# Stick-breaking scores as two products of rounded parts, with the pair's slabs half a slab sooner

## The chip, the cores and the metric

One core of one Trainium2 chip runs the whole program in a single launch. The metric is the device time of that launch in microseconds (us). The kernel before has a median of 1616.56 us over three runs (1614.28 to 1618.91). Engines: PE is TensorE, ACT is ScalarE, DVE is VectorE, POOL is GpSimd, SP issues the transfers.

## The reference

The reference is a first block of two layers (a gMLP and Fourier mixer, then window attention) and a second block. In the second block 528 positions (16 meta tokens and 512 of the sequence) go through one projection `xn @ w_in` and then through two mixers: a state-space scan (SSD) and the "last attention", stick-breaking attention with 16 heads of 64. Then come an output projection, a feed-forward block and a norm. Only the last attention changes:

```python
def stick_breaking_attention(q, k, v):           # 16 heads of 64
    scale = 1.0 / math.sqrt(D)
    def block(args):                             # 128 queries at a time
        i, qi = args
        valid = (key_pos[None, :] < q_pos[:, None]) & (key_pos[None, :] >= pad)
        zlog = jnp.einsum('bqhd,bkhd->bhqk', qi, kp) * scale
        log_beta = jax.nn.log_sigmoid(zlog)
        log_keep = jnp.where(valid, log_beta - zlog, 0.0)
        after = lax.cumsum(log_keep, axis=3, reverse=True) - log_keep
        w = jnp.where(valid, jnp.exp(log_beta + after), 0.0)
        return jnp.einsum('bhqk,bkhd->bqhd', w, vp)
```

## The kernel before, in words

**Slabs.** Every large weight matrix is streamed as slabs of 128 columns. SP loads a slab to `raw`; POOL splits it (`split`, L767) in two halves of two instructions each into a rounded part `w_hi` and the rest `w_lo`, both of type fp32r; PE multiplies hi by hi, lo by hi and hi by lo (`products`, L2304). There are two slots for split slabs, so POOL starts on a slab when PE is done with the one two before it. A slab of the projection is eight chunks (`slab_chunk`) of six matmuls of 264 columns, and goes to one place in PSUM, `gemm_ps[0]`, which ACT must evacuate (`take`, L1279) before the next slab's first chunk.

**Pairs, units and steps.** The 16 heads are 8 pairs. A pair needs three slabs, of q, k and v. It has nine units: unit 0 is the 16 meta queries of both heads; units 1 to 8 are the four blocks of 128 queries for the first and the second head in turn, with 144, 144, 272, 272, 400, 400, 528 and 528 keys. An iteration (`sb_iteration` on each engine) holds two pairs in 18 steps; there are four, the first and the last written out by themselves. I number the steps of a pair 0 to 8 below; steps 9 to 17 of an iteration repeat them for the other pair. In step u each engine works in this fixed order:

- PE (L2900): one chunk of a coming slab; the scores of unit u+1 (`sb_scores`, L2846); the other chunks that `SB_CHUNKS` gives this step; in steps 1 and 10 the transposes of v; the transposes of the weights of unit u-1, which wait for ACT's exponential of them; the outputs of unit u-2 (even units alone, with the unit before).
- DVE (L2115): the copy of the outputs of unit u-3; for unit u-1 the running sum from the last key to the first (the scan, L2147) and a subtraction (L2150); for unit u+1 mask, positive part and negative part (`sb_start`, L2100).
- ACT (L1355): the copies of the transposed weights of unit u-2 (L1364, L1366); the exponential of unit u-1 (L1387); a `take`, where `SB_TAKE` has one in this step; the two logarithm passes of unit u+1 (`sb_logs`, L1346).

While a pair's units go through steps 0 to 8, the chunks beside them are those of the next pair's slabs. q is taken in step 4, k in step 7, v in step 9 (step 0 of the next pair). POOL goes through the slabs in order (L860); before the slab of q it waits until DVE has finished unit 7 of the pair before, and between slabs it gathers squares for later norms. In the last iteration's second pair PE has early products of the output projection beside the units instead of chunks.

**The scores.** q is scaled and written by two ACT instructions of 64 rows each, so that each head has its 64 rows in a copy whose other 64 rows are zero; k and v are one copy each. A score is then one fp32 matmul of 128 rows: weights q, moving k. The trace shows each fp32 matmul as two records.

**Ahead of the pairs.** The last SSD chunk takes pair 0's q and k between its own exponentials (`chunk`, L1305, L1316 to L1324).

Of the kernel before, what the change touches and what calls it, by code (L numbers as in the profile page):

```python
# [153 lines left out]
def two_blocks(nc, x, c, ctx, c_ctx, norm_g, ada_w, ada_b, w_in_ab, v_norm_g, spatial_w, spatial_b,  # L154
# [5 lines left out]
    with stack:  # L160
# [44 lines left out]
        def plan(*items, start=None):  # L205
# [90 lines left out]
        mix_n, = plan(("mix_n", [P, 40]), start=ssd_odd + 4 * size([P, T2]))  # L296
# [3 lines left out]
        q_even, ks = plan(("q_even", [P, 2, T2]), ("ks", [P, 2, T2]), start=ssd_odd)  # L300
        vs, = plan(("vs", [P, 2, T2]), start=ssd_odd + sum(
            size(shape) for shape in ([P, 2, T2], [P, 3, T2], [P, KC, T2], [P, 2, T2], [P, T2])))
        v_sb, sb_relu, sb_neg, sb_sum, sb_wT = plan(
            ("v_sb", [P, 2, NT, P]), ("sb_relu", [P, SB_BUFS, T2]), ("sb_neg", [P, SB_BUFS, T2]),
            ("sb_sum", [P, SB_BUFS, T2]), ("sb_wT", [P, SB_BUFS, NT, P]), start=mixer)
# [39 lines left out]
        def sem(name):  # L345
# [415 lines left out]
        def _(pool):  # L761
# [97 lines left out]

            for g in range(-2, 24):  # L860
                if g <= 0:
                    pool.wait_ge(s["ssd_operands"], (g0 + 3 + g - g0z - 3) // 2 + 1)
# [3 lines left out]
                slab((g0 + 3 + g) // 2, (g0 + 3 + g) % 2, True)  # L866
                if g == 0:
# [8 lines left out]
                if g >= 4 and g % 3 == 1:  # L876
                    ysb_square(g // 3 - 1)
# [24 lines left out]
        def _(act):  # L902
# [2213 lines left out]
```

## Time and profile before

| | us |
|---|---|
| median of three runs | 1616.56 |
| the profiled execution | 1612.91 |
| its span, first to last instruction | 1611.1 |
| PE busy in the span | 1546.4 (96%) |
| DVE, POOL, ACT busy | 1024.8, 885.3, 507.3 |
| the last attention's steps, about | 851 to 1133 of the span |
| one pair there, from window to window | 33.0 to 34.4 |

A pair's window in this stage has PE busy for some 31 to 32 of 33 to 34 us, DVE for 25 to 28, ACT for some 19 and POOL for 14 to 28. A busy PE is counted from modelled ends of pipelined matmuls, so the start-to-start times of its records say more than their lengths. An engine's idle time stands in brackets with what ended it.

### The profile page before, as it was taken

The numbers are of one execution on the slowest core, as the hardware profiler recorded it, in microseconds if no ns is written. First come the engines' busy times: TensorE is split into PE (matmuls) and PEld (weight loads), VectorE is DVE, ScalarE is ACT, GpSimd is POOL, SyncE is SP. The second block draws the span as 40 slices with busy tenths as digits, with TensorE's granted clock in tenths as the row PEclk, the third lists the DMA queues.
The fourth block names the chain that finished last, engine by engine and source line by source line (L and its number), as shares of the span: only waits on it lengthen the run. The fifth ranks groups of instructions, "written<-read, shape, count | busy, mean of one in ns | idle before, by whom it ended". The sixth has DMA issues, their size and how long they took to land.

```text
span 1611.1 us, 28791 instructions
## 1 busy us (share of the span) xinstructions
PE 1546.4 (96%) x10686; PEld 1352.3 (84%) x10686; DVE 1024.8 (64%) x1602; ACT 507.3 (31%) x1047; POOL 885.3 (55%) x830
## 2 busy tenths in 40 slices
PE   5999999999999999999988999998999999999998
PEld 4888877897888888999987888887998998988886
DVE  4499847469828876865767878875336666565002
ACT  4311012131137763333345555554214110111001
POOL 1455431567684408663428744344572777777981
PEclk9999999999999999999999999999999999999999
DMA  9437421323210002232111111112131333333331
GB/s 320 125 118 210 156 72 53 92 66 92 79 52 2 23 6 79 79 92 65 41 40 50 43 53 53 39 44 62 53 92 40 91 91 91 91 94 111 121 118 52
DMA packets 188971, 131.11 MB, mean 81 GB/s; under 512 B 5279, under 2 KB 171711, under 8 KB 188751
## 3 DMA queue, kind: packets, MB, share of 16 engines
q1 hardware_dynamic: 188878, 129.82, 26.5%
q8 instruction: 65, 1.06, 0.3%
q14 instruction: 28, 0.22, 0.0%
HBM read 127.71 MB, written 2.10 MB: 81 GB/s over the span
## 4 chain that ended last, share of the span: by engine, by line
PE 87%; DVE 7%; ACT 3%; issue 2%; DMA 1%; SPq 0%; DVEq 0%; ACTq 0%
PE ps L2316 20%; PE ps L2317 19%; PE ps L2319 19%; PE ps L3048 3%; PE ps L3047 3%; PE ps L3046 3%; PE ps L2640 2%; PE ps L2664 2%; PE ps L2961 2%; DVE sb_sum L2147 2%; PE ps L2627 1%; DMA ada_first<-in_ada_w 1%; DVE op_lo L1538 1%; PE ps L2869 1%; PE ps L2937 1%
## 5 line engine op out<-in xcount | busy, mean ns | idle before, releaser
L773 POOL TENSOR_SCALAR w_hi<-raw 128x512 fp32r<-128x512 f32 x322 | 244.4, 759 | 600.3 <-PE ps L2319 229.2
L775 POOL TENSOR_TENSOR w_lo<-raw,w_hi 128x512 fp32r<-128x512 f32 x322 | 462.2, 1435 | 26.8
L2316 PE MATMUL ps<-xn_hi,w_hi 128*128 128x264 f32 (+1 forms) x800 | 234.2, 313 | 8.5 <-ACT q_even L1285 3.3
L2316 PE MATMUL ps<-op_hi,w_hi 128*128 128x512 f32 x608 | 215.6, 355 | 1.6 <-DVE op_lo L1538 1.4
L2317 PE MATMUL ps<-xn_lo,w_hi 128*128 128x264 f32 (+1 forms) x800 | 212.7, 286 | 0.0
L2317 PE MATMUL ps<-op_lo,w_hi 128*128 128x512 f32 x608 | 204.9, 354 | 0.0
L2319 PE MATMUL ps<-op_hi,w_lo 128*128 128x512 f32 x608 | 177.9, 352 | 0.0
L2316 PEld LDWEIGHTS ps<-xn_hi,w_hi 128*128 128x128 f32 x800 | 152.1, 190 | 21.9 <-issue 13.5
L2316 PE MATMUL ps<-u_hi,w_hi 128*128 128x258 f32 (+1 forms) x528 | 162.1, 321 | 0.9 <-DVE u_lo L2208 0.4
L2319 PE MATMUL ps<-xn_hi,w_lo 128*128 128x264 f32 (+1 forms) x800 | 162.9, 285 | 0.0
L2317 PE MATMUL ps<-u_lo,w_hi 128*128 128x258 f32 (+1 forms) x528 | 162.0, 320 | 0.0
L2317 PEld LDWEIGHTS ps<-xn_lo,w_hi 128*128 128x128 f32 x800 | 152.4, 190 | 6.0 <-issue 3.3
L2316 PEld LDWEIGHTS ps<-op_hi,w_hi 128*128 128x128 f32 x608 | 114.1, 188 | 34.7 <-issue 4.4
L2319 PE MATMUL ps<-u_hi,w_lo 128*128 128x258 f32 (+1 forms) x528 | 140.0, 319 | 0.0
L2317 PEld LDWEIGHTS ps<-op_lo,w_hi 128*128 128x128 f32 x608 | 114.3, 188 | 17.2
L2319 PEld LDWEIGHTS ps<-xn_hi,w_lo 128*128 128x128 f32 x800 | 125.2, 190 | 0.0
L1624 DVE SCALAR_TENSOR_TENSOR ada_acc<-ada_ring,cond,ada_acc 128x512 f32 (+1 forms) x112 | 107.7, 1028 | 1.8 <-DVE ada_acc L1624 1.4
L2316 PEld LDWEIGHTS ps<-u_hi,w_hi 128*128 128x128 f32 x528 | 99.9, 189 | 9.3 <-issue 0.7
L2317 PEld LDWEIGHTS ps<-u_lo,w_hi 128*128 128x128 f32 x528 | 99.6, 189 | 7.9
L2319 PEld LDWEIGHTS ps<-op_hi,w_lo 128*128 128x128 f32 x608 | 99.0, 188 | 7.3
L2319 PEld LDWEIGHTS ps<-u_hi,w_lo 128*128 128x128 f32 x528 | 87.3, 188 | 7.7
L2147 DVE TENSOR_TENSOR_SCAN sb_sum<-sb_relu,sb_neg 128x144 f32<-128x144 f32 (+4 forms) x72 | 77.3, 1074 | 0.1
(458 smaller groups left out, 3211.2 us busy)
## 6 DMA issues: line engine op xcount, KB each, us to landing
raw<-in_w_in SPq DMA_DIRECT2D x45, 512.0 KB, 3.6
raw<-in_w_up SPq DMA_DIRECT2D x44, 512.0 KB, 3.7
ada_ring<-in_ada_w SPq DMA_DIRECT2D x14, 1024.0 KB, 5.3
raw<-in_w_down SPq DMA_DIRECT2D x22, 512.0 KB, 3.2
raw<-in_w_in_ab SPq DMA_DIRECT2D x20, 512.0 KB, 5.5
raw<-in_w_in_c SPq DMA_DIRECT2D x20, 512.0 KB, 3.7
ada_first<-in_ada_w SPq DMA_DIRECT2D x4, 2048.0 KB, 16.4
raw<-in_w_out SPq DMA_DIRECT2D x16, 512.0 KB, 3.8
```

Source lines behind the costliest of these rows:

```text
L773: steps(nc.gpsimd.tensor_scalar(hi, r, 1.0, 0.0, ALU.mult, ALU.add))
L775: nc.gpsimd.tensor_tensor(lo, r, hi.bitcast(F32), ALU.subtract)\
L1624: steps(nc.vector.scalar_tensor_tensor(acc(c_), w[:, k, :], by, acc(c_), ALU.mult, ALU.add))
L2147: steps(nc.vector.tensor_tensor_scan(total[:, nk - 1::-1], relu[:, nk - 1::-1], neg[:, nk - 1::-1], 0.0, ALU.add, ALU.add))
L2316: mm(o[:, 512 * b:512 * b + n], w_h[:, k, :], hi[:, k0 + k, c0:c0 + n], start=a, stop=False)
L2317: mm(o[:, 512 * b:512 * b + n], w_h[:, k, :], lo[:, k0 + k, c0:c0 + n], start=False, stop=False)
L2319: ins = mm(o[:, 512 * b:512 * b + n], w_l[:, k, :], hi[:, k0 + k, c0:c0 + n], start=False, stop=z)
L2640: ins = nc.tensor.transpose(bank(0, 2)[:, b * P:(b + 1) * P], p_sb[:, u % ATT_BUFS, 1 + b * P:1 + (b + 1) * P], ident[:, :])
L2664: ins = mm(att_out(st)[HEAD * par:HEAD * par + HEAD, :], v_st[:, g % 2, tiles[b], :], pT[:, (2 * st + par) % PT_BUFS, b * P:(b + 1) * P], ...
L3046: mm(o, f_hi[:, k, tok], w_h[:, half], start=(k == 0), stop=False)
L3047: mm(o, f_hi[:, k, tok], w_l[:, half], start=False, stop=False)
L3048: return mm(o, f_lo[:, k, tok], w_h[:, half], start=False, stop=(k == FC - 1))
```

## The change

- The scores become two fp32r products. q of a head is rounded (`take_hi`) and its low part, what the rounding left, is put into the head's other 64 rows; `k1` has the rounded k in both halves of the rows, `k2` the low part of k in the head's own half and zeros in the other. `scored` adds q·`k1` and q·`k2`, so that high·high, low·high and high·low are summed. Unit 0 uses the same two products in fp32.
- Each slab of q, k or v is now evacuated by one ACT instruction into `staged_sb`. `take_hi`, which stands behind `sb_logs` in ACT's step, makes the rounded copies from there: two of 64 rows for q, four for k. POOL makes the low parts (`low_parts`): two subtractions of 64 rows each for q and for k. A take of k waits for q's low parts, a take of v for k's; the scores wait for all of them.
- The running sums are written over the positive parts (`sb_sum = sb_relu`); the wait that this needs moves from the scan to `sb_start`.
- `SB_CHUNKS` is new; in a steady pair it gives steps 0 to 8 the chunks 2, 0, 4, 4, 3, 3, 2, 3, 3 instead of 4, 0, 3, 3, 2, 3, 3, 2, 4. q is taken in step 3 instead of 4, k in step 6 instead of 7; v stays. Iterations begin two chunks before the end of a slab instead of four.
- POOL's order: q's low parts behind the split of the pair's slab of v, k's low parts ahead of the split of the next slab of q, and the squares of outputs one slab later.

```diff
-        SB_CHUNKS = {0: 4, 2: 3, 3: 3, 4: 2, 5: 3, 6: 3, 7: 2, 8: 4, 9: 4,
-                     11: 3, 12: 3, 13: 2, 14: 3, 15: 3, 16: 2, 17: 4}
-        SB_TAKE = {0: (0, 2, -1), 4: (1, 0, 0), 7: (1, 1, 1), 9: (1, 2, 2), 13: (0, 0, 3), 16: (0, 1, 4)}
+        SB_CHUNKS = {0: 2, 2: 4, 3: 4, 4: 3, 5: 3, 6: 2, 7: 3, 8: 3, 9: 2,
+                     11: 4, 12: 4, 13: 3, 14: 3, 15: 2, 16: 3, 17: 3}
+        SB_TAKE = {0: (0, 2, -1), 3: (1, 0, 0), 6: (1, 1, 1), 9: (1, 2, 2), 12: (0, 0, 3), 15: (0, 1, 4)}
...
+            def low_parts(pair, kind, splits):
+                m = pair % 2
+                pool.wait_ge(s["split"], splits)
+                pool.wait_ge(s["sb_hi"], 3 * pair + kind + 1)
+                for half in range(2):
+                    h = head_rows(half)
+                    if kind == 0:
+                        staged(nc.gpsimd.tensor_tensor(qs[m][head_rows(1 - half), half, :], staged_sb[h, :],
+                                                       qs[m][h, half, :].bitcast(F32), ALU.subtract))
+                    else:
+                        staged(nc.gpsimd.tensor_tensor(k2[m][half][h, :], staged_sb[h, :],
+                                                       k1[m][h, half, :].bitcast(F32), ALU.subtract))
+                pool.sem_inc(s["sb_lo"], 1)
+
             for g in range(-2, 24):
+                if g % 3 == 0:
+                    low_parts(g // 3, 1, g0 + 3 + g)
...
                 slab((g0 + 3 + g) // 2, (g0 + 3 + g) % 2, True)
+                if g % 3 == 2 and (g + 1) // 3 < SB_PAIRS:
+                    low_parts((g + 1) // 3, 0, g0 + 4 + g)
...
-            def take(m, kind, done):
-                act.wait_ge(s["slab_done"], done)
-                if kind == 0:
-                    for half in range(2):
-                        h = slice(HEAD * half, HEAD * half + HEAD)
-                        ins = nc.scalar.activation(two(qs[m][h, half, :]), seg2(gemm_ps[0][h, :]), ACT.Copy,
-                                                   scale=ATT_SCALE)
-                else:
-                    ins = nc.scalar.copy(two((ks, vs)[kind - 1][:, m, :]), seg2(gemm_ps[0]))
-                ins.then_inc(s["sb_evac"], 1)
+            def take(m, kind, n, i=0):
+                act.wait_ge(s["slab_done"], g0 + n + 6 * i)
+                if kind:
+                    act.wait_ge(s["sb_lo"], (n - 1) // 3 * 2 + kind + 4 * i)
+                nc.scalar.activation(two(staged_sb[:, :]), seg2(gemm_ps[0]), ACT.Copy,
+                                     scale=1.0 if kind else ATT_SCALE).then_inc(s["sb_evac"], 1)
+
+            def take_hi(m, kind, n, i=0):
+                if kind == 2:
+                    return
+                act.wait_ge(s["sb_evac"], n + 6 * i)
+                for half in range(2):
+                    h = head_rows(half)
+                    ins = nc.scalar.copy((k1 if kind else qs)[m][h, half, :], staged_sb[h, :])
+                ins.then_inc(s["sb_hi"], 1)
+                if kind == 1:
                     for half in range(2):
+                        ins = nc.scalar.copy(k1[m][head_rows(1 - half), half, :], staged_sb[head_rows(half), :])
+                    ins.then_inc(s["sb_hi"], 1)
...
                     if sb_scored(u + 1, last):
                         sb_logs(i, u + 1)
+                    if u in SB_TAKE and (u <= len(SBU) or not last):
+                        m, kind, g = SB_TAKE[u]
+                        take_hi(m, kind, 3 + g + 1, i)
...
-                pe.wait_ge(s["sb_evac"], 3 * m + 2 + 6 * i)
+                pe.wait_ge(s["sb_hi"], 3 * m + 3 + 6 * i)
+                pe.wait_ge(s["sb_lo"], 2 * m + 2 + 4 * i)
...
+                def scored(o, q_u, head, c0, c1, dt=F32R):
+                    mm(o, q_u.bitcast(dt), k1[m % 2][:, head, c0:c1].bitcast(dt), start=True, stop=False)
+                    return mm(o, q_u.bitcast(dt), k2[m % 2][head][:, c0:c1].bitcast(dt), start=False, stop=True)
```

## Rows read from the trace of the kernel before

**Rows 1.** The page: the chain that ended last, share of the span by engine.

```profile
PE 87%; DVE 7%; ACT 3%; issue 2%; DMA 1%; SPq 0%; DVEq 0%; ACTq 0%
```

**Rows 2.** Window of a pair: stretch, us; busy PE, PEld, DVE, ACT, POOL; clock; DMA.

```profile
1058.70:1091.70 33.00, 31.26 (x261) 27.17 (x259) 25.25 (x52) 17.97 (x48) 14.25 (x14) 1.00 0.17 49
```

**Rows 3.** Timeline of PE, one pair: start us, length us, instruction, [idle before, releaser].

```profile
1074.83 0.88 PE L2961 MATMUL ps<-sb_wT,v_sb 128*64 128x128 f32 x12
...
1076.62 1.10 PE L2872 MATMUL ps<-ks,q_even 128*128 128x512 f32 x2
...
1077.69 0.28 PE L2317 MATMUL ps<-xn_lo,w_hi 128*128 128x264 f32 x1
...
1078.30 0.60 PE L2937 MATMUL ps<-ident,sb_sum 128*16 128x128 f32 x4
1079.24 0.36 PE L2316 MATMUL ps<-xn_hi,w_hi 128*128 128x264 f32 x1 [0.34 <-ACT ks L1288]
...
1086.08 0.28 PE L2316 MATMUL ps<-xn_hi,w_hi 128*128 128x264 f32 x1
...
1086.82 0.29 PE L2316 MATMUL ps<-xn_hi,w_hi 128*128 128x264 f32 x1
...
1088.19 0.71 PE L2937 MATMUL ps<-ident,sb_sum 128*16 128x128 f32 x5 [0.49 <-ACT sb_sum L1387]
```

**Rows 4.** Timeline of PE in the window attention: its fp32r products.

```profile
560.45 0.34 PE L2618 MATMUL ps<-k_st,q_st 128*128 128x384 f32 x1
560.62 0.22 PE L2621 MATMUL ps<-masks,ident_r 128*128 128x128 f32 x1
560.68 0.27 PE L2625 MATMUL ps<-masks,ident_r 128*128 128x128 f32 x1
```

**Rows 5.** Groups of ACT instructions by shape: count, busy us, mean ns.

```profile
L1285 ACT ACTIVATE q_even<-ps 64x528 f32<-64x528 f32 x8 | 4.8, 604 | 3.0 <-PE ps L2319 3.0
...
L1295 ACT COPY q_odd<-zeros 64x528 f32<-64x528 f32 x2 | 1.3, 629 | 1.4 <-DVE xbc L2078 1.4
```

**Rows 6.** Timeline of ACT in steps 6 and 7 of a pair.

```profile
1075.54 0.65 ACT L1353 ACTIVATE sb_neg<-sb_neg 128x528 f32<-128x528 f32 x1
...
1076.23 0.46 ACT L1366 COPY sb_wT<-ps 128x384 f32<-128x384 f32 x1
1077.59 0.54 ACT L1387 ACTIVATE sb_sum<-sb_sum 128x400 f32<-128x400 f32 x1 [0.89 <-DVE sb_sum L2150]
```

**Rows 7.** Timeline of DVE in steps 7, 8 and the next.

```profile
1076.98 0.57 DVE L2150 TENSOR_TENSOR sb_sum<-ps,sb_sum 128x400 f32<-128x400 f32 x1
...
1077.76 0.30 DVE L2107 TENSOR_TENSOR ps<-ps,before 128x128 f32<-128x128 f32 x1 [0.21 <-PE ps L2872]
...
1078.84 0.70 DVE L2112 SCALAR_TENSOR_TENSOR sb_neg<-sb_relu,ps 128x528 f32<-128x528 f32 x1
1079.46 1.25 DVE L2147 TENSOR_TENSOR_SCAN sb_sum<-sb_relu,sb_neg 128x528 f32<-128x528 f32 x1
...
1084.40 0.29 DVE L2138 COPY ysb<-ps 128x128 f32<-128x128 f32 x1 [2.46 <-PE ps L2961]
1084.61 2.12 DVE L2147 TENSOR_TENSOR_SCAN sb_sum<-sb_relu,sb_neg 128x528 f32<-128x528 f32 x1
```

**Rows 8.** Timeline of POOL beside the last row of rows 7.

```profile
1084.32 1.29 POOL L775 TENSOR_TENSOR w_lo<-raw,w_hi 128x512 fp32r<-128x512 f32 x1
```

**Rows 9.** Groups of POOL instructions by shape: a subtraction of 64 rows.

```profile
L800 POOL TENSOR_TENSOR q_st<-q_t,q_st 64x512 fp32r<-64x512 f32 x16 | 20.9, 1306 | 1.3
```

**Rows 10.** Timeline of ACT at the end of the SSD.

```profile
838.16 0.60 ACT L1288 COPY ks<-ps 128x528 f32<-128x528 f32 x1 [1.16 <-PE ps L2319]
840.29 0.23 ACT L1326 ACTIVATE dec<-acs 128x32 f32<-128x32 f32 x1 [1.53 <-DVEq L2060]
```

**Rows 11.** Windows around an idle PE: columns as in rows 2.

```profile
827.30:829.70 2.40, 0.06 (x2) 0.07 (x1) 2.31 (x4) 2.19 (x4) 0.00 (x0) 1.00 0.54 145
830.40:833.80 3.40, 3.40 (x18) 3.40 (x18) 0.37 (x1) 0.00 (x0) 0.00 (x0) 0.50 0.00 0
```

More of the change, by code:

```diff
@@ L294, in two_blocks @@
                                 start=ssd_odd + size([P, 2, T2]))
-        mix_n, = plan(("mix_n", [P, 40]), start=ssd_odd + 4 * size([P, T2]))
         assert size([P, XC, P]) + size([P, D]) <= size([P, 2, T2]) + size([P, 3, T2])
         xst, xdt = (xst, xst_odd), (xdt, xdt_odd)
[L300 to L303, printed above, removed]
+        q_even, k1_even, k2_even0 = plan(("q_even", [P, 2, T2], F32R), ("k1_even", [P, 2, T2], F32R),
+                                         ("k2_even0", [P, T2], F32R), start=ssd_odd)
+        staged_sb, k2_even1 = plan(("staged_sb", [P, T2]), ("k2_even1", [P, T2], F32R), start=ssd_odd + sum(
+            size(shape) for shape in ([P, 2, T2], [P, 3, T2], [P, KC, T2], [P, 3, T2])))
+        v_sb, sb_relu, sb_neg, k1_odd, k2_odd0, sb_wT, q_odd, k2_odd1, mix_n = plan(
             ("v_sb", [P, 2, NT, P]), ("sb_relu", [P, SB_BUFS, T2]), ("sb_neg", [P, SB_BUFS, T2]),
-            ("sb_sum", [P, SB_BUFS, T2]), ("sb_wT", [P, SB_BUFS, NT, P]), start=mixer)
-        q_odd, = plan(("q_odd", [P, 2, T2]), start=mixer + sum(
-            size(shape) for shape in ([P, 2, NT, P], [P, SB_BUFS, T2], [P, SB_BUFS, T2], [P, SB_BUFS, T2], [P, SB_BUFS, NT, P])))
+            ("k1_odd", [P, 2, T2], F32R), ("k2_odd0", [P, T2], F32R), ("sb_wT", [P, SB_BUFS, NT, P]),
+            ("q_odd", [P, 2, T2], F32R), ("k2_odd1", [P, T2], F32R), ("mix_n", [P, 40]), start=mixer)
+        assert 38144 + size([P, 40]) <= ssd_odd - mixer
+        sb_sum = sb_relu
         qs = (q_even, q_odd)
+        k1 = (k1_even, k1_odd)
+        k2 = ((k2_even0, k2_even1), (k2_odd0, k2_odd1))
         sq2, hp2 = plan(("sq2", [P, 3, T2]), ("hp2", [P, 3, T2]), start=mixer + size([P, KC, T2]))
@@ L875, in _ @@
                         gated_square(k)
-                if g >= 4 and g % 3 == 1:
+                if g >= 5 and g % 3 == 2:
                     ysb_square(g // 3 - 1)
@@ L1319, in chunk @@
                         clear_other(0)
-                        take(0, 0, g0 + 1)
+                        take(0, 0, 1)
+                        take_hi(0, 0, 1)
                 if more:
@@ L1323, in chunk @@
                 else:
-                    take(0, 1, g0 + 2)
+                    take(0, 1, 2)
+                    take_hi(0, 1, 2)
                 act.wait_ge(s["dec_in"], j + 1 + 2 * i)
@@ L1389, in sb_iteration @@
                         m, kind, g = SB_TAKE[u]
-                        take(m, kind, g0 + 3 + g + 1 + 6 * i)
+                        take(m, kind, 3 + g + 1, i)
                     if sb_scored(u + 1, last):
                         sb_logs(i, u + 1)
+                    if u in SB_TAKE and (u <= len(SBU) or not last):
+                        m, kind, g = SB_TAKE[u]
+                        take_hi(m, kind, 3 + g + 1, i)
             g0m = SLAB0["wo_2"]
@@ L2106, in sb_start @@
                 dve.wait_ge(s["sb_scores"], SBN * i + u + 1)
+                sb_wait(dve, "sb_wt", SBN, i, u - SB_BUFS + 1)
                 steps(nc.vector.tensor_tensor(own, own, mask[0:nq, :], ALU.add))
@@ L2863, in sb_scores @@
                     for half in range(2):
-                        ins = mm(z_ps[32 * half:32 * half + 32, 0:META], qs[m % 2][:, half, 0:32],
-                                 ks[:, m % 2, 0:META], start=True, stop=True)
+                        ins = scored(z_ps[32 * half:32 * half + 32, 0:META], qs[m % 2][:, half, 0:32], half, 0, META, F32)
                 else:
@@ L2868, in sb_scores @@
                     if SB_BANKS[u % SBN][1] == 1:
-                        ins = mm(z_ps[:, 0:nk], q_u, ks[:, m % 2, 0:nk], start=True, stop=True)
+                        ins = scored(z_ps[:, 0:nk], q_u, par, 0, nk)
                     else:
-                        mm(z_ps[:, S - META:S], q_u, ks[:, m % 2, 0:META], start=True, stop=True)
-                        ins = mm(z_ps[:, S:S + blk * P], q_u, ks[:, m % 2, META:nk], start=True, stop=True)
+                        scored(z_ps[:, S - META:S], q_u, par, 0, META)
+                        ins = scored(z_ps[:, S:S + blk * P], q_u, par, META, nk)
                 ins.then_inc(s["sb_scores"], 1)
@@ L2901, in sb_iteration @@
                 first = isinstance(i, int) and i == 0
-                chunk = 0 if first else -4
+                chunk = 0 if first else -2
                 for u in range(sb_steps(last)):
```

11 lines of the change are left out of this document (6 added, 5 removed).

## The prediction

> **What bounds the kernel now.** I read the page first: PE holds 87% of the chain that ended last [rows 1]. That suggests that time taken off PE comes off the program, but it is a mean over stages, so I then took the windows of the last attention, one pair each. There PE is busy 31.3 of 33.0 us and DVE 25.3 [rows 2]: PE leads, and DVE is close enough to take over in single steps. So the stage has to be followed step by step, on the timelines of PE, ACT and DVE, asking at each step which arrival PE waits for. In the pair shown two PE waits stand out. Before 1079.24 it waits for the take of k, and before the transposes at 1088.19 for ACT's exponential of the largest unit, although four chunks stand ahead of them [rows 3]. The second wait is a chain: DVE's copy of outputs could not begin before PE's outputs were done (2.46 us idle), then came the scan with 2.12 us, the subtraction, ACT's exponential, and only then PE [rows 3, 7]. Nothing that shortens PE's own work shortens that chain.
>
> **The change part by part, for a steady pair.**
>
> *Scores.* The fp32 matmul of 512 columns starts at 1076.62; the second matmul of the chunk behind it starts at 1077.69, and a chunk's matmuls are 0.74/6 = 0.12 us apart (1086.08 to 1086.82), so the scores took 0.95 us, 1.86 ns a column [rows 3]. In fp32r 384 columns take 0.17 us and 128 take 0.06, 0.44 ns a column [rows 4]. Two products are 0.88, four times 0.44 would be 1.76; I take 0.85 ns saved per column, as overheads stay. That is 0.23, 0.34 and 0.435 us for 272, 400 and 512 columns. For 144 columns I take nothing: two products at the 0.12 us spacing of a chunk's matmuls are 0.24, what four passes of 0.06 cost too. Twice the sum, for two heads: −2.0 us a pair (bounds: 0 if every product were held to the old rate, −2.3 with 144 columns counted). Unit 0 doubles its four fp32 matmuls: +0.2, between 0 and 4 × 0.12.
>
> *Chunks.* In step 0 of the next pair two chunks stand where four did. PE already waited 0.49 us there [rows 3], and the end of that step is set by the DVE chain above, so the two chunks leave a longer wait behind, and 2 × 0.74 = 1.5 us of PE work goes to steps 2 to 8: +1.5 (0 if those steps waited anyway).
>
> *Takes.* k's take now falls into step 6, where the outputs of unit 4 and the transposes cover it. Before, the transposes began at 1078.30, four at 0.11 us, and the next chunk came at 1079.24: 0.45 us goes. q's take is one instruction of 0.60 us instead of two of 0.604 [rows 5], but in step 3 no outputs cover it: no change, ±0.3.
>
> *Copies of the high parts.* This is the step I weigh most. In step 6 ACT has logarithm passes of unit 7, then the new `take_hi` of k, and behind it, in step 7, the copies of transposed weights and the exponential of unit 6, for which PE's transposes wait. Four copies of 64 rows cost 4 × 0.60 to 0.63 us [rows 5], 2.45 us. Now: the second logarithm pass ends at 1076.19, the weight copies at 1076.69, and the exponential could start 0.89 us before DVE let it, ending at 1078.13; PE's transposes began at 1078.30 [rows 3, 6]. So the slack is 0.89 us on ACT and 0.17 on PE. After the change DVE no longer sits in front (it waits for less, since step 6 of PE is shorter), and ACT sets the time: from the end of DVE's `sb_start` of unit 7, 1.33 for the two logarithm passes of 0.65, 2.45 for the copies, 0.6 for the weight copies, 0.54 for the exponential, 4.95 us with the gaps. PE's step 7 begins at the same moment within 0.2 us: after unit 5's subtraction DVE needs 1.78 us for that `sb_start` (one such runs from 1077.76 to 1079.54) [rows 7], while ACT and PE need 0.54 for the exponential, 0.44 for four transposes and 0.88 for the outputs of unit 4 [rows 3, 6]. Its work ahead of the transposes is three chunks and the scores of unit 8, 2.2 + 0.66 = 2.85 us. PE stands still for 4.95 − 2.85 = 2.1 us. Bounds: 0, if DVE ran far ahead, and 2.45. Queued behind the transposes are the outputs, the next chunks and scores. q's two copies (1.2 us) stand in step 3 and fall before an exponential that PE reaches after three chunks; I give them nothing (bound 0.7).
>
> *Low parts.* POOL gets four subtractions of 64 rows, 1.306 us at 512 columns [rows 9], 1.35 at 528: 5.4 us a pair, which its 14.25 of 33 us [rows 2] can hold. k's come after the first two copies: 1.33 + 1.25 + 2.75 = 5.3 us after the same `sb_start`; the scores of the next pair's unit 0 come in step 8 behind a chunk, at 4.95 + 0.44 + 0.74 = 6.1. They are hidden, but only because PE is held up already; without that hold they would be late by 1.4 us themselves. The other price is paid by DVE. A 528-key scan took 1.25 us at 1079.46 and 2.12 at 1084.61, under a POOL subtraction from 1084.32 to 1085.61 [rows 7, 8]. q's low parts and the squares behind them now fall on the scans of units 4 and 5, where DVE sets the pace: two scans, about 0.45 us each, +0.9 (bounds 0 and 2 × 0.87).
> The longer scan overlapped the POOL subtraction for 1.00 us and was 0.87 us longer [rows 7, 8]. The Trainium skill gives a rule for it ("SBUF — State Buffer", section "Who interferes with whom"): a VectorE instruction with two SBUF inputs shares a port with GpSimd, and whichever is second is fully blocked. By that rule a scan loses up to a whole subtraction, so the term would be up to 2.6 instead of 0.9 and the sum as much larger; the trace agrees with blocking, 0.87 us lost of 1.00 shared.
>
> *The sum in place.* The moved wait is for transposes that PE has issued before the scores that `sb_start` waits for too; the scan keeps its two inputs and its width. Nothing, either way.
>
> *Sum of a pair:* −2.0 + 0.2 + 1.5 − 0.45 + 2.1 + 0.9 = +2.25 us. Seven pairs carry the next pair's slabs: +15.8.
>
> *Ends.* The last pair has no chunks and no takes ahead of q and k: −2.0 + 0.2 = −1.8. At the SSD's end ACT gets four copies between 838.76 and 840.29, where it was idle 1.53 us [rows 10]: 2.45 − 1.53 = +0.9 on the exponentials that DVE waits for. In the first pair POOL still has gates and squares of the SSD, and k's low parts come later than above: +1 (0 to 3). Together +0.1.
>
> Total +15.9 on the profiled execution's 1612.9 (span 1611.1 and 1.8 around it): 1628.8. That execution lies 3.7 us under the median of the runs, so a median would be near 1632; I forecast 1630.
>
> **The rivals.**
>
> *The clock falls in the new waits* (slower still). The one stretch where PE was idle for over 2 us near here, 827.3 to 829.7, was followed by 3.4 us at a granted clock of 0.50, the lower of the two levels, 1.2 GHz, while the pair's windows ran at 1.00 [rows 2, 11]. A wait of 2.1 us in each pair could bring that; 3.4 us at half speed loses 1.7 us of PE work. Seven times: +12, so 1642; against it speaks that PE's other work lies close around the wait.
>
> *PE's saving arrives* (faster). If ACT's copies are hidden, because DVE runs ahead far enough that ACT starts them 2 us earlier, and POOL's subtractions hit no critical scan, a pair is −2.0 + 0.2 + 1.5 − 0.45 = −0.75, in all −7 us: 1606 to 1609; if the moved chunks cost nothing either, −2.25 a pair and −17: 1596 to 1600. For it: PE's 87% of the chain [rows 1]. Against it: ACT stood idle for only 0.89 us before it was needed again [rows 6], and DVE cannot start unit 7 before PE's scores of it. It decides at a delay of the exponential under about 0.6 us.
>
> *The parts cancel* (same). With half of the stall (1.0) and no blocked scans a pair is +0.25: 1615 to 1619.
>
> **How the numbers follow.** The forecast, one long wait in step 7 of each pair and a pair near 35.5 us: 0.55, and 1622 to 1637 by itself. The clock besides: 0.13. Cancelling: 0.15. Faster: 0.17. A difference within 0.3%, about 4.9 us, can't be told from none. So faster 0.17, same 0.15, slower 0.68, and the range is 1608 to 1642: it takes in the milder faster case and the clock.
>
> **What would show it.** Right: in the profile after, PE idle by 1.5 to 2.5 us before the transposes of unit 6 in each pair, ended by ACT's L1387, and just before it four ACT copies of 64x528 in a row; score matmuls of 512 columns some 0.22 us apart; windows of a pair at 35 to 36 us; PE idle about 1.7 us before the transposes of unit 8. Wrong: pairs of 33 us or less, PE waiting for nothing in step 7, or the scores held by POOL's low parts instead (then the place is step 8 and not step 7). If the scores are not near half their length, the first term fails and the time is higher still.

## The result and the profile after

The changed kernel takes 1633.0 us (median of 4 runs, 1631.6 to 1634.2) against 1615.5 before (four runs; 1616.56 was the median of the first three): ratio 1.0104, 95% interval 1.0086 to 1.0123, slower. The profiled execution is 18.7 us longer in its span (1629.8 against 1611.1).

PE's share of the chain that ended last fell from 87% [rows 1] to 81%, and what it lost went to DVE, ACT and POOL:

```profile
PE 81%; DVE 9%; ACT 4%; issue 2%; POOL 2%; DMA 1%; SPq 0%; DVEq 0%; ACTq 0%; POOLq 0%
```

The seven pairs of the last attention that carry the next pair's slabs, cut where v's transposes begin, are the table to work with. Columns as in [rows 2]; first three of the pairs before (fifth to seventh), then all seven after. Within a row: the stretch, its length, then the busy time (with the number of instructions) of PE, PEld, DVE, ACT and POOL, the clock and the DMA columns:

```profile
988.40:1021.60 33.20, 31.73 (x264) 27.63 (x263) 26.03 (x52) 19.43 (x51) 14.22 (x15) 1.00 0.17 48
1021.60:1055.70 34.10, 31.78 (x264) 27.69 (x263) 27.46 (x56) 18.74 (x50) 14.71 (x15) 1.00 0.16 46
1055.70:1089.00 33.30, 31.71 (x265) 27.68 (x263) 25.49 (x52) 18.19 (x49) 14.35 (x15) 1.00 0.17 48
```

```profile
853.00:891.10 38.10, 30.58 (x246) 27.67 (x247) 27.44 (x53) 21.23 (x54) 34.70 (x28) 0.96 0.16 42
891.10:929.50 38.40, 31.76 (x269) 28.72 (x268) 27.31 (x54) 21.68 (x55) 33.15 (x28) 0.96 0.16 43
929.50:966.00 36.50, 31.91 (x269) 28.47 (x269) 25.57 (x54) 22.34 (x56) 22.93 (x22) 0.95 0.17 44
966.00:1002.80 36.80, 31.84 (x268) 28.58 (x267) 25.96 (x55) 21.50 (x55) 20.91 (x18) 0.95 0.16 44
1002.80:1037.80 35.00, 30.45 (x269) 27.38 (x268) 25.38 (x54) 22.29 (x56) 20.78 (x19) 1.00 0.17 45
1037.80:1074.90 37.10, 32.01 (x270) 28.89 (x269) 26.27 (x55) 21.62 (x55) 21.15 (x19) 0.95 0.16 43
1074.90:1109.70 34.80, 30.29 (x268) 27.29 (x266) 25.08 (x53) 20.86 (x53) 20.81 (x19) 1.00 0.16 46
```

Two things are to be seen. In the fifth and the seventh pair, where the clock is full, PE's busy time fell by 1.35 us (31.72 to 30.37) and the pair still grew by 1.65 (33.25 to 34.9): PE is now idle for 4.5 us a pair, where it was for 1.5. The second, third, fourth and sixth pair have a clock of 0.95 or 0.96, which before only the first had: a stretch of 3.4 us at half speed in each. From start to start of v's transposes the seven are 256.7 us against 236.6, +20.1; before them +0.6, after them −2.0.

PE's timeline after, in the fifth pair; columns as in [rows 3]. The first chunk of k's slab, behind the take of q; the transposes of unit 5; the scores of unit 8, with the chunk behind them; then the transposes of unit 6, the scores of the next unit 0 and the transposes of unit 8. Ahead of them, for the first of these, the same place in the fifth pair before:

```profile
1000.38 0.39 PE L2316 MATMUL ps<-xn_hi,w_hi 128*128 128x264 f32 x1 [0.28 <-ACT q_odd L1285]
```

```profile
1012.94 0.39 PE L2357 MATMUL ps<-xn_hi,w_hi 128*128 128x264 f32 x1 [0.48 <-ACT staged_sb L1311]
...
1022.86 0.60 PE L2984 MATMUL ps<-ident,sb_relu 128*16 128x128 f32 x4 [0.63 <-ACT sb_relu L1426]
...
1025.17 0.48 PE L2906 MATMUL ps<-k_even,q_even 128*128 128x512 f32 x1
1025.49 0.40 PE L2907 MATMUL ps<-k_even,q_even 128*128 128x512 f32 x1
1025.73 0.28 PE L2357 MATMUL ps<-xn_hi,w_hi 128*128 128x264 f32 x1
...
1028.88 0.60 PE L2984 MATMUL ps<-ident,sb_relu 128*16 128x128 f32 x4 [1.52 <-ACT sb_relu L1426]
...
1030.40 0.22 PE L2906 MATMUL ps<-k_odd,q_odd 128*32 128x16 f32 x3 [0.18 <-POOLq L880]
...
1037.10 0.71 PE L2984 MATMUL ps<-ident,sb_relu 128*16 128x128 f32 x5 [1.28 <-ACT sb_relu L1426]
```

The 512-column scores take 0.56 us (1025.17 to 1025.73), where [rows 3] had 0.95. The wait ahead of unit 6's transposes is 1.52 us, where there was none; the one ahead of unit 8's is 1.28, where there was 0.49 [rows 3] and, in the fifth pair, 0.55. Ahead of unit 5's transposes there are 0.63 us, where there was no wait either. Only k's take has become free: PE waited 0.25 us for it in the fifth pair before.

ACT ahead of unit 6's exponential, which answers to [rows 6]: the four copies of k, then the weights' copies, and the exponential without any idle time in front of it, where it had 0.89 us:

```profile
1025.19 1.26 ACT L1321 CAST k_odd<-staged_sb 64x528 fp32r<-64x528 f32 x2
1026.47 1.28 ACT L1325 CAST k_odd<-staged_sb 64x528 fp32r<-64x528 f32 x2
...
1027.81 0.46 ACT L1405 COPY sb_wT<-ps 128x384 f32<-128x384 f32 x1
1028.29 0.54 ACT L1426 ACTIVATE sb_relu<-sb_relu 128x400 f32<-128x400 f32 x1
```

DVE in steps 6, 7 and the last [rows 7]: two scans of 400 keys (units 5 and 6), and the chain of unit 8, with the copy of outputs still in front:

```profile
1020.23 1.40 DVE L2188 TENSOR_TENSOR_SCAN sb_relu<-sb_relu,sb_neg 128x400 f32<-128x400 f32 x1
...
1024.63 0.98 DVE L2188 TENSOR_TENSOR_SCAN sb_relu<-sb_relu,sb_neg 128x400 f32<-128x400 f32 x1
...
1034.09 0.29 DVE L2181 COPY ysb<-ps 128x128 f32 x1 [2.77 <-PE ps L3008]
1034.33 1.30 DVE L2188 TENSOR_TENSOR_SCAN sb_relu<-sb_relu,sb_neg 128x528 f32<-128x528 f32 x1
```

The scan of unit 8 took 2.02 to 2.23 us in all seven pairs before, beside a subtraction of POOL's split as in [rows 7, 8]; after, it takes 1.25 to 1.50 in six of them (2.30 in the second).

POOL beside them [rows 8]: the squares lie on the first scan, k's low parts end at 1030.21, and the scores that need them start 0.19 us later:

```profile
1019.71 1.07 POOL L855 TENSOR_TENSOR mix_sq<-ysb 128x528 f32<-128x528 f32 x1 [0.18 <-POOL q_odd L875]
1020.86 1.89 POOL L856 TENSOR_TENSOR mix_sq<-mix_sq 128x528 f32<-128x528 f32 x1
1026.59 3.62 POOL L878 TENSOR_TENSOR k_odd<-staged_sb,k_odd 64x528 fp32r<-64x528 f32 x2 [3.85 <-ACT k_odd L1321]
```

In the first two pairs, where POOL has more squares ahead of k's low parts, the same scores wait 1.52 and 1.19 us; the second, where the low parts end at 919.48:

```profile
919.64 0.30 PE L2906 MATMUL ps<-k_even,q_even 128*32 128x16 f32 x4 [1.19 <-issue]
```

Windows where the clock falls, as in [rows 11]: around the end of the third pair, with its wait for unit 8 in it, and just behind:

```profile
963.60:967.20 3.60, 1.50 (x13) 1.21 (x12) 3.38 (x9) 2.36 (x7) 3.19 (x4) 1.00 0.54 146
...
967.40:970.70 3.30, 3.21 (x24) 2.77 (x25) 1.87 (x6) 0.73 (x3) 0.81 (x1) 0.50 0.30 68
```

### The profile page after: what moved, and what is told of

Read it like the earlier page. It is cut to its first block, busy times and chain, and to the rows that moved or that the text cites. A ratio compares the mean times of both kernels' runs of the same rounds, so it can differ in the third digit from the quotient of the medians.

```text
span 1629.8 us, 29046 instructions
## 1 busy us (share of the span) xinstructions
PE 1538.7 (94%) x10718; PEld 1353.8 (83%) x10718; DVE 1020.1 (63%) x1602; ACT 530.2 (33%) x1087; POOL 938.4 (58%) x862
## 4 chain that ended last, share of the span: by engine, by line
PE 81%; DVE 9%; ACT 4%; issue 2%; POOL 2%; DMA 1%; SPq 0%; DVEq 0%; ACTq 0%; POOLq 0%
PE ps L2357 19%; PE ps L2358 18%; PE ps L2360 18%; PE ps L3094 3%; PE ps L3093 3%; PE ps L3095 3%; PE ps L2681 2%; PE ps L2705 2%; DVE sb_relu L2188 2%; PE ps L3008 1%; PE ps L2668 1%; DVE op_lo L1580 1%; DMA ada_first<-in_ada_w 1%; PE ps L2659 1%; PE ps L2984 1%
## 5 line engine op out<-in xcount | busy, mean ns | idle before, releaser
L2357 PE MATMUL ps<-xn_hi,w_hi 128*128 128x264 f32 (+1 forms) x800 | 221.8, 297 | 8.9 <-ACT staged_sb L1311 6.9
L2357 PEld LDWEIGHTS ps<-op_hi,w_hi 128*128 128x128 f32 x608 | 114.1, 188 | 34.5 <-issue 4.4
L2188 DVE TENSOR_TENSOR_SCAN sb_relu<-sb_relu,sb_neg 128x144 f32<-128x144 f32 (+4 forms) x72 | 70.7, 982 | 0.2 <-issue 0.2
## 6 DMA issues: line engine op xcount, KB each, us to landing
ada_first<-in_ada_w SPq DMA_DIRECT2D x4, 2048.0 KB, 15.9
```

Source lines behind the costliest of these rows:

```text
L2188: steps(nc.vector.tensor_tensor_scan(total[:, nk - 1::-1], relu[:, nk - 1::-1], neg[:, nk - 1::-1], 0.0, ALU.add, ALU.add))
L2357: mm(o[:, 512 * b:512 * b + n], w_h[:, k, :], hi[:, k0 + k, c0:c0 + n], start=a, stop=False)
```

## The experiments

All times are medians of 4 to 11 runs with a profile; ratios are against the kernel before on the same chip (1614.2 to 1615.7 us there). Totals mix the waits with the clock's falls, so each is read beside the fifth and seventh pair, which a fall seldom met. "Pair" below is those two, against 35.0 and 34.8 us in the changed kernel and 33.2 and 33.3 before.

**Scores at the old rate.**

```
-  mm(o, q_u.bitcast(dt), k1[m % 2][:, head, c0:c1].bitcast(dt), start=True, stop=False)
-  return mm(o, q_u.bitcast(dt), k2[m % 2][head][:, c0:c1].bitcast(dt), start=False, stop=True)
+  return mm(o, q_u.bitcast(F32), k1[m % 2][:, head, c0:c1].bitcast(F32), start=True, stop=True)
```

> The changed kernel with the scores of blocks 1 to 4 as one fp32 product of the stacked q with the rounded k (the low part of k is left out of the scores), nothing else. Times against the changed kernel's 1633.0 us. Forecast's theory (the two rounded products save about 2.0 us in each of eight pairs, and half or more of it is on the path): 12 to 16 us slower, 1645 to 1649. Rival A (the scores lie beside waits for other engines, so their rate doesn't reach the end): within 3 us, 1630 to 1636. Rival B (PE does the rounded products no faster in this place, two of them taking as long as one in fp32): faster or the same, at most 1633.

1631.7 us, ratio 1.0117 (1.0095 to 1.0139): no change that can be told from the changed kernel. The fifth and seventh pair:

```profile
1003.60:1039.20 35.60, 31.91 (x264) 27.72 (x263) 25.44 (x54) 22.41 (x56) 20.75 (x19) 1.00 0.16 44
...
1075.60:1111.30 35.70, 31.90 (x265) 27.71 (x263) 24.96 (x53) 21.07 (x54) 20.77 (x20) 1.00 0.15 45
```

The edit also leaves one fp32 product of two in unit 0's scores, which the expectation does not say. PE is busy for 1.5 us more in a pair, so the rounded products do save that; the pair grows by 0.75 us. Half of the saving had gone into waits. The other half does not show in the total: in the profiled execution only two of the seven pairs (the first and third) have a lower clock, where the changed kernel had five, and the seven together are 257.1 us against 256.7. My theory's 12 us was wrong, rival A's outcome right.

**Less added work on ACT, on POOL, on both.** The copies of the rounded k (first pair of lines), POOL's subtractions (second), with the remaining columns filled with zeros once before the stage. With the copies cut, the low part holds all of k in those columns; with both cut, their scores are left out:

```
-  ins = nc.scalar.copy(k1[m][head_rows(1 - half), half, :], staged_sb[head_rows(half), :])
+  ins = nc.scalar.copy(k1[m][head_rows(1 - half), half, 0:16], staged_sb[head_rows(half), 0:16])
...                          # the copies of k's own half: the same
-  staged(nc.gpsimd.tensor_tensor(k2[m][half][h, :], staged_sb[h, :],
+  staged(nc.gpsimd.tensor_tensor(k2[m][half][h, 0:16], staged_sb[h, 0:16],
...                          # q's low part: the same
```

> The changed kernel with ACT's four copies of the rounded k (two for its own half, two for the other) cut to the first 16 of 528 columns; the other columns of the rounded k are zero. ACT is then held about 0.7 us less for each of the four. Forecast's theory (ACT held by these copies keeps back the exponential of unit 6, and the PE waits ahead of its transposes): PE's idle time of about 1.45 us there goes in seven pairs, 8 to 11 us faster than 1633.0, so 1622 to 1625. Rival A (the clock that fell in new places is the loss, and the copies' wait only moves): within 3 us. Rival B (POOL's low parts are the main part): within 3 us here, and more in the next kernel.

> The changed kernel with POOL's four subtractions of a pair that make the low parts of q and k cut to the first 16 of 528 columns; the other columns of the low parts are zero. Waits and counts stay. Forecast's theory (POOL's port time slows the scans by 0.9 us in each of seven pairs): 5 to 8 us faster than 1633.0, so 1625 to 1628. Rival B (POOL's low parts are the main part of the loss, through the scans and through the scores that wait for them): 12 us faster or more, at most 1621. Rival A (clock): within 3 us.

> The two cuts together: ACT's copies of the rounded k and POOL's low parts all at 16 of 528 columns (the rest zero). Forecast's theory: the two terms add, 13 to 19 us faster than 1633.0, so 1614 to 1620; what is then left against the kernel before is the two chunks more in the last step of a pair (+1.5 each) and the scores (-2.0 each), together near nothing, so this should come out within 6 us of 1615.5. Rival (the terms hide one another, each wait lying beside the other): no more than 3 us beyond the faster of the two alone.

1632.3 (ratio 1.0123, 1.0107 to 1.0139), 1631.1 (1.0106, 1.0091 to 1.0122) and 1626.6 us (1.0079, 1.0056 to 1.0102): all three missed my numbers. The fifth pair of each, and for both cuts the seventh too:

```profile
1003.20:1037.00 33.80, 30.39 (x268) 27.33 (x268) 25.36 (x52) 20.65 (x56) 20.89 (x19) 1.00 0.17 47
```

```profile
1001.40:1036.20 34.80, 30.57 (x270) 27.36 (x269) 25.21 (x53) 22.36 (x56) 14.72 (x18) 1.00 0.17 45
```

```profile
1002.80:1036.10 33.30, 30.48 (x268) 27.28 (x266) 24.89 (x52) 20.64 (x56) 15.88 (x19) 1.00 0.17 47
...
1071.10:1104.10 33.00, 30.43 (x268) 27.31 (x268) 23.95 (x52) 19.29 (x54) 15.67 (x19) 1.00 0.17 49
```

There the terms are plain: ACT's copies 1.2 us, POOL's subtractions 0.2, both 1.75, which brings the pair back to the length before. They do not simply add: a wait that is removed is partly handed on while the other stands. The totals don't show it for two reasons. My zero fill is work itself: the stage began 4.0, 2.1 and 6.6 us later than in the changed kernel. And the clock still falls: with both cuts the first four pairs run at 0.90 to 0.97.

**The schedule by itself.** The kernel before with the changed plan of chunks and takes:

```
-  SB_CHUNKS = {0: 4, 2: 3, 3: 3, 4: 2, 5: 3, 6: 3, 7: 2, 8: 4, 9: 4, ...
+  SB_CHUNKS = {0: 2, 2: 4, 3: 4, 4: 3, 5: 3, 6: 2, 7: 3, 8: 3, 9: 2, ...
```

> The kernel before with only the changed schedule: the changed chunk counts per step, the changed steps in which q and k are taken, and the first chunk two instead of four ahead; scores, copies and buffers as before, nothing left out. Forecast's theory (+1.5 us a pair because two chunks left the last step and no longer cover its wait, -0.45 because k is taken sooner): +1.05 in each of seven pairs, 7 to 11 us over the kernel before's 1614 to 1615.5, so 1621 to 1626. Rival B (all of the loss comes from the work that was added on ACT and POOL, the schedule costs nothing): within 3 us of before.

1625.6 us, ratio 1.0065 (1.0050 to 1.0081), as forecast, and +1.25 us a pair (34.5 in the fifth and the seventh). With no added work on ACT or POOL, PE waits 1.07 to 1.24 us for unit 8 in the third to seventh pair. The fifth:

```profile
997.00:1031.50 34.50, 31.85 (x264) 27.68 (x262) 24.76 (x52) 19.52 (x51) 14.79 (x15) 1.00 0.16 46
```

But the wait for unit 8 is only half of it. In that pair it grew by 0.62 (from 0.55); the wait for k's take, 0.25, is gone; and the wait for q's take, still two instructions here and now in step 3, grew by 0.81 (from 0.28). That last part is not in the changed kernel in this size, where q's take is one instruction and PE waits 0.48.

```profile
1008.09 0.39 PE L2316 MATMUL ps<-xn_hi,w_hi 128*128 128x264 f32 x1 [1.09 <-ACT q_odd L1285]
...
1030.74 0.71 PE L2937 MATMUL ps<-ident,sb_sum 128*16 128x128 f32 x5 [1.17 <-ACT sb_sum L1387]
```

The wait for unit 8 grew by less than the 1.5 us of chunks that had left, because its chain became shorter. The scan now starts just ahead of POOL's subtraction instead of 0.29 us behind it [rows 7, 8]: it takes 1.25 us instead of 2.0 to 2.2, and the subtraction takes 2.28 instead of 1.29:

```profile
1028.02 1.25 DVE L2147 TENSOR_TENSOR_SCAN sb_sum<-sb_relu,sb_neg 128x528 f32<-128x528 f32 x1
```

```profile
1028.06 2.28 POOL L775 TENSOR_TENSOR w_lo<-raw,w_hi 128x512 fp32r<-128x512 f32 x1
```

**The two waits taken away one by one, no work left out.** First the wait for unit 8: in a pair's last step DVE copies unit 6's output out of PSUM behind unit 8's scan and subtraction.

```
+  late = u % len(SBU) == 0
+  if not late:
+      copy_out()
   if sb_live(i, u - 1):
       ...                      # scan, subtraction
+  if late:
+      copy_out()
```

> The changed kernel, but in the last step of a pair DVE makes the scan and the subtraction of unit 8 first and copies the output of unit 6 out of PSUM after them, so that the scan no longer stands behind PE's outputs. Nothing left out. Theory C (the runs so far: cutting ACT's copies or POOL's low parts alone took some 4 us from the stage's seven pairs, both together 12, so several short waits lie behind one another in each pair, and one removed is partly handed on): PE's 1.1 to 1.6 us ahead of the transposes of unit 8 goes, worth 0.6 to 0.9 us a pair, 4 to 8 us faster than 1633, so 1625 to 1629. Rival D (the wait is handed on whole, to the exponential or to the v product): within 3 us of 1633.

1624.7 us, ratio 1.0061 (1.0043 to 1.0079): 8 us faster, PE no longer waits there, and a pair is 1.0 us shorter (33.8 in the seventh). The profiled execution is the fastest of the five (1619.9; the others 1622.2 to 1627.8), so its clock is no measure of the others'. The fifth pair:

```profile
994.90:1028.90 34.00, 30.40 (x267) 27.38 (x268) 25.33 (x54) 22.31 (x56) 21.83 (x19) 1.00 0.13 35
```

Then the wait for unit 6: k's slab comes first, so that its four copies fall in the shorter steps 3 and 4; the copies are spread.

```
-  c0 = (OFF_Q, OFF_K, OFF_V)[j % 3] + (j // 3) * P
+  c0 = (OFF_K, OFF_Q, OFF_V)[j % 3] + (j // 3) * P
...
   take(m, kind, 3 + g + 1, i)
+  take_hi(m, kind, 3 + g + 1, i, 0)
   sb_logs(i, u + 1)
-  take_hi(m, kind, 3 + g + 1, i)
+  take_hi(m, kind, 3 + g + 1, i, 1)
+  ...                          # k's copies to the other half: one step later
```

> The changed kernel with the order of a pair's slabs turned from q, k, v to k, q, v, so that the four copies and two subtractions of k fall in steps 3 and 4, and only the two copies and two subtractions of q in step 6; the copy of the first half comes ahead of the logarithms and POOL starts on each half when its copy is done; the two copies to the other half come a step later. Nothing left out. Theory C: PE's 1.45 us ahead of the transposes of unit 6 goes without cutting any work; with less POOL time beside the scans of units 6 and 7, 5 to 9 us faster than 1633, so 1624 to 1628. Rival D (the copies only move to steps 3 and 4 and hold PE there as long): within 3 us of 1633. Rival A (the clock's falls decide): no change in the sum although PE's idle time falls.

1632.5 us, ratio 1.0110 (1.0092 to 1.0128): nothing. The last three of the pairs say why:

```profile
1003.40:1037.40 34.00, 30.52 (x268) 27.31 (x268) 25.39 (x52) 22.72 (x56) 20.90 (x19) 1.00 0.16 46
1037.40:1075.40 38.00, 33.06 (x269) 29.66 (x269) 27.26 (x56) 21.97 (x55) 21.79 (x19) 0.91 0.15 42
1075.40:1109.20 33.80, 30.47 (x269) 27.28 (x267) 24.56 (x52) 21.38 (x54) 20.71 (x19) 1.00 0.17 48
```

The fifth and seventh are 1.0 us shorter, as theory C has it. The sixth, with the wait for unit 8 (1.23 us) and one of 1.77 us ahead of unit 0's transposes close together, has twice as long at half clock (0.91 instead of 0.95) and is 0.9 us longer (38.0 against 37.1), the fourth 1.6. Rival A was right about this total.

> Both edits of the two kernels above, nothing left out. Theory C: both new waits of a pair go, and with them PE's idle time of about 4.5 us a pair falls to about 2.5; the scores' gain of some 1.5 to 2 us a pair is then at last on the path, 14 to 22 us faster than 1633, so 1611 to 1619: level with the kernel before or a little faster. Rival D: no more than 3 us beyond the better of the two alone. Rival A (the clock): idle time falls but the sum stays above 1624.

Both edits: 1614.5 us, ratio 0.9997 (0.9986 to 1.0007), 18.5 us faster than the changed kernel where the two alone gave 8.4 and 0.5. In the pairs they only add up, 1.9 us:

```profile
992.30:1025.40 33.10, 30.52 (x266) 27.35 (x266) 26.28 (x53) 22.70 (x56) 20.80 (x19) 1.00 0.17 48
...
1058.70:1091.60 32.90, 30.47 (x267) 27.36 (x267) 25.73 (x53) 21.46 (x54) 20.64 (x19) 1.00 0.18 49
```

The rest goes with the clock: of the third to seventh pair none has a fall any more, and the third, fourth and sixth are 3.4, 3.4 and 3.8 us shorter than in the changed kernel. What was left stood in the first two pairs, 36.8 and 36.6 us. PE waits 2.52 us ahead of the scores of unit 0 of the second pair (PE's row), and POOL squares gated rows ahead of q's low parts, so that these end at 882.90:

```profile
883.05 0.22 PE L2921 MATMUL ps<-k_odd,q_odd 128*32 128x16 f32 x3 [2.52 <-issue]
```

```profile
876.30 1.53 POOL L855 TENSOR_TENSOR mix_sq<-zs 128x528 f32<-128x528 f32 x1 [0.18 <-POOL mix_sq L853]
...
879.47 3.43 POOL L875 TENSOR_TENSOR q_odd<-staged_sb,q_odd 64x528 fp32r<-64x528 f32 x2 [0.24 <-POOL mix_sq L856]
```

**The squares behind the slabs.**

```
-  if g in (2, 3, 5, 6):
-      for k in (2 * (g - 2 - g // 4), 2 * (g - 2 - g // 4) + 1):
-          gated_square(k)
-  if g >= 5 and g % 3 == 2:
-      ysb_square(g // 3 - 1)
+  if 3 <= g <= 13 and g % 3 != 2:
+      gated_square(2 * (g // 3 - 1) + g % 3)
+  if g >= 6 and g % 3 == 0:
+      ysb_square(g // 3 - 2)
+  if g == 23:
+      ysb_square(6)
```

> The last kernel (k slab first, output of unit 6 copied out later) with POOL's squares moved off the low parts and the long scans: the gated rows' squares one at a time behind the first and second slab of pairs 1 to 4 instead of two at a time ahead of q's low part of the first two pairs, the squares of a pair's outputs behind the first slab of the next pair but one. Nothing left out. Theory C (the rounded scores' gain is on the path once no wait for POOL or ACT stands in its way): the waits of 2.5 and 2.2 us ahead of the scores of unit 0 in the first two pairs go, and about 0.3 us a pair ahead of the transposes of unit 5; 5 to 8 us faster than the last kernel's 1614.5, so 1606 to 1610. Rival D (POOL's work only meets other scans): within 3 us of 1614.5.

1608.4 us, ratio 0.9965 (0.9951 to 0.9978): faster than both kernels. The first two pairs:

```profile
852.50:886.80 34.30, 30.73 (x246) 27.75 (x246) 27.08 (x54) 21.48 (x53) 28.08 (x24) 0.95 0.12 32
886.80:920.00 33.20, 30.54 (x268) 27.38 (x268) 26.24 (x53) 22.00 (x55) 21.16 (x20) 1.00 0.18 49
```

**Two more edits on that version.** PE's scores ahead of a slab's first chunk, and the chunks spread 3, 3, 2, 4, 4 over steps 2 to 6.

```
+  ahead = j < chunks and chunk % KC == 0 and u % len(SBU) in (4, 7)
+  if ahead and j == 0 and sb_scored(u + 1, last):
+      sb_scores(i, u + 1)
...                          # and not again behind the chunk
```

> The kernel with the squares later, and in steps 4 and 7 PE's scores ahead of the first chunk of a slab, which waits for ACT to empty the product's bank. Nothing left out. Theory C: PE's 0.5 us ahead of the first chunk in step 4 and up to 0.4 us in step 7 are filled with scores: 0.5 to 0.9 us a pair, 4 to 6 us faster than the kernel without this edit. Rival: the scores then wait for their own bank, and nothing changes (within 2 us), or unit 5 starts sooner and only waits later.

```
-  SB_CHUNKS = {0: 2, 2: 4, 3: 4, 4: 3, 5: 3, 6: 2, ...
+  SB_CHUNKS = {0: 2, 2: 3, 3: 3, 4: 2, 5: 4, 6: 4, ...
```

> The kernel with the squares later, and 3, 3, 2, 4, 4 chunks instead of 4, 4, 3, 3, 2 in steps 2 to 6, with k taken in step 4: more of PE's work beside the chains of the longer units 4 and 5, less in steps 2 and 3. Nothing left out. Theory C: PE's 0.5 us ahead of the transposes of unit 5 goes, a pair is 0.3 to 0.5 us shorter, 2 to 4 us faster than the kernel without this edit. Rival: the shorter cover in steps 2 to 4 brings the same wait there: within 2 us, or slower.

1610.3 us (0.9975, 0.9965 to 0.9984) and 1607.6 (0.9958, 0.9945 to 0.9972): neither is told apart from 1608.4. The first fills PE's wait ahead of the chunk, and waits of 0.5 us appear ahead of unit 3's transposes and of unit 8's scores. The second makes the second pair 32.1 us, but in step 4 of the fifth a DVE instruction of another stage stands ahead of unit 3's scan and runs 1.71 us, the scan behind it 1.58, and PE waits 1.95 us (2.00 in the third pair). Without this edit the same instruction stands in the same place (1.14 us, the scan 1.58), and PE does not wait for it there; so the rival was right about this step:

```profile
996.03 1.71 DVE L2177 SCALAR_TENSOR_TENSOR ys_lo<-zs,cols,ys_hi  x1
```

**Waits filled with products of zero,** to see what the clock's falls cost the changed kernel:

```
+  if j == chunks - 1 and u and u % len(SBU) in (0, 7) and chunk % KC:
+      for b, (c0, n) in enumerate(SEG_2):
+          mm(gemm_ps[0][:, 512 * b:512 * b + n], zeros[:, :], xn_hi[:, 0, c0:c0 + n].bitcast(F32),
+             start=False, stop=False)
```

> The changed kernel with two products of a zero tile (2x264 columns in fp32, adding zero) put ahead of the last chunk in the last step of a pair and in step 7, where PE waits afterwards anyway for the exponentials of units 8 and 6: PE works there instead of idling, some 0.8 to 0.9 us each. Nothing left out. Theory A in part (four stretches at half clock inside the stage, each costing half its 3.4 us, stand behind these waits, and are some 7 us of the changed kernel's loss): PE's idle time falls by about 1.7 us a pair, the stretches at half clock inside the stage go, and with them 4 to 7 us: 1626 to 1629. Theory C alone (the falls of the clock cost nothing beyond the waits that they stand in, since the chain through DVE and ACT sets the pace there): within 3 us of 1633. If the waits are not there when the products run, or the product is longer than the wait: slower, 1636 to 1645.

1627.9 us, ratio 1.0093 (1.0080 to 1.0107). The median is 5 us below the changed kernel's, though the two intervals overlap; the trace is clearer. The third, fifth and sixth pair:

```profile
926.60:961.90 35.30, 32.23 (x277) 28.93 (x276) 25.90 (x54) 22.27 (x56) 24.45 (x23) 1.00 0.17 46
...
999.70:1034.80 35.10, 32.28 (x278) 28.96 (x277) 25.44 (x54) 22.38 (x56) 19.95 (x19) 1.00 0.17 45
1034.80:1070.70 35.90, 31.25 (x273) 28.07 (x272) 26.61 (x55) 21.55 (x55) 22.11 (x19) 1.00 0.16 44
```

From the second to the seventh pair one stretch at half clock is left (in the fourth) of four. The third and sixth are 1.2 us shorter than after the change (36.5, 37.1), the second 2.4, and the fifth is as long as it was, with 1.8 us more of PE's time in it; the fourth, which keeps its fall, is 1.0 longer. So the added products lay in the waits, and the falls do cost time, some 1.2 us each in the third and sixth.

## Why the prediction was right

Forecast 1630, measured 1633.0; +15.9 forecast and +18.7 found between the profiled executions. The direction, both places of waiting and the windows of 35 us came out; the split of the sum did not, and part of the agreement is luck. In the fifth pair the growth can be read from PE's rows. Its busy time fell by 1.28 us (31.73 to 30.45), and its waits grew by 3.07: unit 6's transposes +1.52, unit 8's +0.73, unit 5's +0.63, q's take +0.20, the scores of unit 0 +0.18, the transposes of unit 0 +0.06, k's take −0.25. That is +1.8, and the pair grew from 33.2 to 35.0. Term by term:

- **Scores, −1.8 with unit 0.** PE's busy time fell by 1.3 to 1.5, and the 512-column product by 0.39 instead of 0.435. Put back to the old rate, they cost 0.75 on the path: half is waited away. This term was over-sized, because I priced it as if every step were PE's.
- **Schedule, +1.5 −0.45 = +1.05.** In the changed kernel the waits for unit 8 and for the two takes grew by 0.68 together; with the schedule alone the pair grew by 1.25, of which 0.8 is q's take, which I had put at no change. The place was the one named, the end of the last step, and turning the order of two DVE jobs removes that wait. The 1.5, however, took the chain in front of it as fixed, and that chain moved too: POOL's subtraction no longer holds up unit 8's scan, which became some 0.8 us shorter, so the wait grew by 0.6 to 0.8 and reached 1.1 to 1.35 in five of the seven pairs, not 1.7. That the run with the schedule alone came out as forecast is luck: one wait too large in the sum, one left out.
- **ACT's copies, +2.1.** The order of instructions was as forecast, the wait 1.41 to 1.54 us (at the lower edge of what I named as the sign), and 1.0 to 1.2 on the path (k slab first; copies cut). ACT's 4.95 us from the end of `sb_start` to the end of the exponential came out (1023.92 to 1028.83, 4.91). PE's own step was too short in the sum: it began 0.28 us later and ran 3.2 us instead of 2.85. The bound 0 to 2.45 held the wait.
- **Low parts, +0.9.** Cutting them gave back 0.2 in the pair that shows it, with the squares left in place. Behind q's low parts the squares do slow unit 5's scan: 1.40 us for 400 keys with them on it (the first runs 0.55 us into it), 0.98 without, which agrees with the Trainium skill's rule that I weighed ("SBUF — State Buffer", "Who interferes with whom"); but in that step PE's wait is only 0.6 us. The scores of unit 0 found k's low parts nearly in time in the fifth pair (0.18 us of waiting), as forecast; in the second, which I did not set apart, they waited 1.19. (The 1.4 us by which they would be late "without that hold" come to 1.3 by the prediction's own terms; nothing rests on it.)
- **Sum:** +1.65 found in the fifth and seventh pair, +2.25 forecast. The prices from the runs, −0.75, +1.25, +1.0 to 1.2 and +0.2, add up to 1.7 to 1.9, but each was taken with the other waits in place, and ACT's and POOL's together were worth 1.75; so that this sum comes close proves nothing. The account by rows above does not depend on it.
- **The clock.** I gave it 0.13 and a case of its own. It came in part: four more falls, in the second, third, fourth and sixth pair. The last three grew by 2.6, 2.8 and 3.0 us (from 33.9, 34.0 and 34.1); less 1.65 each, that leaves 1.0 to 1.4 a fall, against 1.7 that I had worked out. The second grew by 4.6 (from 33.8); in the 2.95 beyond 1.65 the fall and the late low parts are not told apart. That I left the clock out of the sum and over-sized the waits' terms nearly cancelled, which is luck: 7 × 2.25 = 15.8 forecast; found 7 × 1.65 = 11.6, with 3.5 in the third, fourth and sixth pair, 2.95 in the second and 2.1 in the first beyond that.
- **Ends.** The first pair grew by 3.8, so 2.1 beyond the rest (forecast 1, bounds 0 to 3); the SSD's end by 0.6 (0.9); what follows the seven pairs fell by 2.0 (1.8).

What stays open: why the clock falls after some of these waits and not after others of the same length was not tried beyond filling them. How many falls an execution has is known from one profiled execution of each kernel; of the others only the mean granted clock is on record. It is 0.987 to 0.989 in the four runs of the changed kernel, 0.990 to 0.992 in the eleven with both waits taken away, 0.990 to 0.994 in the five with the waits filled, and has a median of 0.991 (0.987 to 0.993) over 48 runs of the kernel before. So the lower clock of the changed kernel is not a chance of the one that was profiled.

## What to carry over

Time saved on the leading engine comes through only in the steps where that engine is not already waiting: before pricing a saving at full rate, find for each step which chain arrives last, and look for the two instructions on another engine whose order could be turned. Work moved out of a step does not leave a wait of its own length either: follow what else the move shifts, as here POOL's split, which left the scan that ended the chain and gave back half. Two waits in one loop body can each look worthless to remove, and be worth more than their sum together, so read single undisturbed iterations as well as the total. And an experiment that fills what it cut adds work elsewhere: look where the stage starts before reading its end.

## What the runs showed beyond that

Products of zero, added to PE's work, made the kernel no slower and its clock steadier: 1.8 us more of PE's busy time in the fifth pair at 35.1 us instead of 35.0, and one pair at a lower clock instead of four from the second pair on. And the rate of PE's scores could be put back by 1.5 us a pair without a change of the total that can be told: the undisturbed pairs grew by 0.75, and fewer pairs had a fall of the clock. And of a 528-key scan and a subtraction of POOL that started within 0.3 us of each other, the one that started first took its usual time and the other about 1 us more: the scan 2.12 with the subtraction at 1.29 [rows 7, 8], the scan 1.25 with the subtraction at 2.28 under the schedule alone.
